# Output tiles of a decoder layer: four stores a tile for eight, and the first three residuals added later

## The chip, the core and the metric

One NeuronCore of a Trainium2 chip runs the whole program. The metric is the device time of one execution, in microseconds (us). Engines: PE (TensorE, matrix products), DVE (VectorE), ACT (ScalarE), POOL (GpSimd) and SP (SyncE); here SP issues nearly all transfers, and each of its issues takes time on its queue. Every engine works through its own program in order and waits on semaphores.

## The reference, cut to what matters

One layer of a hybrid decoder on 512 prompt positions and 8 single new tokens (520 columns in all), width 2048, float32:

```
h   = rms_norm(x, norm_g)
u, gp, q, k, v, ga = split(h @ w_in)                # 2048 x 6144
mix = [ pool_mix(u) * silu(gp) ; dilated_attention(q, k, v) * silu(ga) ]
x   = x + mix @ w_out                               # 2048 x 2048
y   = rms_norm(x, final_norm_g)
```

What is at stake here is the last part: the product with `w_out`, the residual `x +`, and the final norm, whose mean square runs over all 2048 channels of a row.

## The kernel before, in words

Every float32 operand is split into a high part (ACT) and a low part (DVE), and a product is made of three matmuls. The input projection and attention fill `IN_CHUNKS` = 144 steps; the output stage follows, and "step n" below counts from its start. It makes 16 output tiles `d` of 128 channels each, transposed (channels on partitions):

- Tiles 0 to 2 (`WOVEN`) are woven with the end of attention, by whole chunks of `w_out` (`chunk`). They are done at steps 6, 7 and 8 (`done_at`).
- Tiles 3 to 12 go in five pairs ("duos"). A duo needs fewer products than two plain tiles, with sums of weights made on DVE (`weight_sum`: s1 to s4). Its ten kinds of weight units (w11, s1, s2, std1x, std1y, s3, w12, s4, w22, std2x, and std2y, which PE takes a step into the next duo) are split by ACT and DVE into a ring of six (`unit_hi_of`, `unit_lo_of`) and used by PE (`unit`, line 1030). ACT copies intermediate sums out of PSUM (`snapshot`, L1374; `take_c21`, L1380) and DVE adds up the results (`meet`, L2108). A duo has six steps k = 0 to 5, duo p begins at step 9 + 6p. PE waits for the snapshots, for meets, and for the split units.
- Tile 13 is plain, and tiles 14 and 15 are made in two halves (`half_chunk`, L898, and `row_chunk`, L909); the halves of 14 and 15 are turned by PE (`turn_half`, L916) after ACT has copied them out (`half_evict`, L1322).

What happens to a finished tile d of 0 to 13, with its steps in the kernel before:

1. DVE turns it in blocks of 32 x 32 into one of three buffers `y_sq[d % 3]` (`turn_out`, L1998 to L2000, or `turn_both`, L2115 and L2116), and so releases `yt_done`.
2. SP stores it to a scratch in DRAM (`send_tile`, at step done + 2): four blocks of 32 partitions, for each one transfer of the prompt's part (L633, 64 KB) and one of the eight samples (L635, 1 KB, to a scratch of its own), so eight issues a tile. Together with a load, this makes the transpose complete.
3. SP loads it back as rows (`load_rows`, done + 4, L641 and L643, two issues) after waiting for the stores of that buffer (`y_st`).
4. SP loads the residual and the gain of the final norm into one of three buffers `x_res[d % 3]` (`load_res`, three issues, L648, L650, L651): tiles 0, 1 and 2 all at step 8, tile e of 3 and more at done(e - 3) + 7, after `scale_y` has released the buffer.
5. DVE adds the residual (`add_res`, done + 5, L2014 and L2017), ACT squares and sums the rows (`y_square`, the same step, five instructions of L1333), DVE applies the gain (`scale_y`, done + 6, L2026 and L2027).

What sets the order around the change is written out by hand: for each engine a loop over steps. Within a step SP issues first the weight loads of the duo (`load_duo`, with its waits for a free raw buffer), then `send_tile`, `load_rows` and `load_res`. ACT: first the copies out of PSUM (`duo_early`), then the splits, then further snapshots (`duo_late`), last `y_square`. DVE: low parts, weight sums, `duo_out` (meets, `turn_both`), `add_res`, last `scale_y`. In the steps that matter:

| step | duo, k | SP loads of weights | split into the ring | ACT copies out of PSUM | DVE beside it |
|---|---|---|---|---|---|
| 10 | 0, 1 | a(1), std2x(0) | std1y, s3 | w11's copy at 9, s1's at 10 | |
| 11 | 0, 2 | b(1), std2y(0) | w12, s4, w22 | s2's copy | |
| 12 | 0, 3 | c(1), e(1) | std2x | | |
| 13 | 0, 4 | std1x(1) | w11(1), std2y(0) | s3's copy first | sum s1(1), which needs b(1) and c(1) |
| 14 | 0, 5 | std1y(1) | s1(1) | | sum s2(1), three meets, `turn_both(3)` |
| 15 | 1, 0 | | s2(1), std1x(1) | w11(1)'s copy | sum s3(1) |
| 16 | 1, 1 | a(2), std2x(1) | std1y(1), s3(1) | c21's copy first, s1(1)'s copy last | sum s4(1), fourth meet |

PE begins duo 1 (w11(1)) when the second meet of step 14 is done, and std1x(1) when ACT has made s1(1)'s copy of step 16.

Of the kernel before, what the change touches and what calls it, by code (L numbers as in the profile page):

```python
# [37 lines left out]
Y_ST = 32 * SQS  # L38
# [102 lines left out]
def layer_step(nc, x_prompt, x_sample, state_pool, cache_k, cache_v, norm_g, w_in, pool_w,  # L141
               pool_scale, w_out, final_g, consts, y_prompt, y_sample, pool_state_p, k_win_p,
               v_win_p, pool_state_s, k_new, v_new):
    with ExitStack() as ctx:
# [37 lines left out]
        y_dram = nc.dram_tensor("y_scratch", [KT - 2, SEQ, P], F32, kind="Internal").ap()  # L182
        ys_dram = nc.dram_tensor("ys_scratch", [KT - 2, NB, P], F32, kind="Internal").ap()
# [341 lines left out]

        def duo_banks(p):

            a, b = (pj[0][0], pj[1][0]) if p % 2 == 0 else (pj[1][0], pj[0][0])
            return {"a": a, "b": b, "c": pj[0][1], "d": pj[1][1]}
# [14 lines left out]
        def _(sp):  # L544
# [82 lines left out]
            def send_tile(d):  # L627
                src = y_sq[d % 3]
                sp.wait_ge(yt_done, d + 1)
                rows = y_dram[d].rearrange("(c r) x -> r c x", r=SQ)  # L630
                for a in range(SQS):
                    own = slice(SQ * a, SQ * a + SQ)
                    sp.dma_start(rows[:, :, own], src[own, 0:SEQ].rearrange(  # L633
                        "p (c x) -> p c x", x=SQ)).then_inc(y_st[d % 3], 16)
                    sp.dma_start(ys_dram[d][:, own],  # L635
                                 src[SQ * a:SQ * a + NB, SEQ:SEQ + SQ]).then_inc(y_st[d % 3], 16)

            def load_rows(d):
                cols = slice(P * d, P * d + P)
                sp.wait_ge(y_st[d % 3], Y_ST * (d // 3 + 1))  # L640
                sp.dma_start(y[:, :, cols],  # L641
                             y_dram[d].rearrange("(t p) x -> p t x", p=P)).then_inc(y_in[d % 3], 16)
                sp.dma_start(y_s[0:NB, cols], ys_dram[d]).then_inc(y_in[d % 3], 16)  # L643
# [47 lines left out]
            for step in range(STEPS):  # L691
# [59 lines left out]
                if n == 8:  # L751
                    sp.wait_ge(m_split, len(SPLIT_ORDER) + 2)
                    sp.wait_ge(m_split, len(SPLIT_ORDER))
                    sp.wait_ge(kv_st, KV_ST * PAIRS)
                    for e in range(3):
                        load_res(e)
                if n >= 0:
                    for e in range(KT - 2):
                        if step == done_at(e) + 2:
                            send_tile(e)  # L760
                        if step == done_at(e) + 4:
                            if e == 0:
                                sp.wait_ge(m_split, len(SPLIT_ORDER) + 4)
                            load_rows(e)
                    for e in range(3, KT):
                        if step == done_at(e - 3) + 7:
                            sp.wait_ge(y_scaled, e - 2)
                            load_res(e)
            for e in range(3, KT):
                if done_at(e - 3) + 7 >= STEPS:  # L770
                    sp.wait_ge(y_scaled, e - 2)
                    load_res(e)
# [23 lines left out]
            for s, n in ((kv_st, KV_ST // 16 * PAIRS), (kn_st, PAIRS), (vn_st, PAIRS),  # L796
                         (us_st, SQS * PAIRS), (up_st, SQS * PAIRS), (hist_st, 1),
                         (pmix_st, len(RELOADED)), (stg_st, 2 * len(STAGED)),
                         *((y_st[q], 2 * SQS * ((KT - q) // 3)) for q in range(3)),
# [320 lines left out]
        def _(act):  # L1120
# [278 lines left out]
            for step in range(STEPS):  # L1399
# [47 lines left out]
                for d in range(KT - 2):  # L1447
                    if step == done_at(d) + 5:
                        y_square(d)
# [86 lines left out]
        def _(dve):  # L1536
# [607 lines left out]
            for step in range(STEPS):  # L2144
# [11 lines left out]
                for d in range(KT - 2):  # L2156
                    if step == done_at(d) + 1 and (d < WOVEN or d >= SOLO):
                        turn_out(d)
                    if step == done_at(d) + 5:
                        add_res(d)  # L2160
# [35 lines left out]
                for d in range(KT - 2):  # L2196
                    if step == done_at(d) + 6:
# [120 lines left out]
```

## Time and profile before

| | |
|---|---|
| median of 3 runs | 860.71 us (859.15 to 860.98) |
| the profiled execution | 861.1 us, of which the span of the trace is 859.2 us |
| PE busy | 831.3 us (97% of the span), 6765 matmuls |
| DVE busy | 607.7 us (71%) |
| ACT busy | 396.1 us (46%) |
| stores of tiles (L633, L635) | 56 of 64 KB and 56 of 1 KB |
| mean granted TensorE clock | 0.987 |

The profile is one execution. Busy time counts an instruction from its start to its end. Matmuls overlap in the pipeline (each is shown with 0.28 us and the next starts 0.12 us later at full clock), so idle time of PE is read from the marks "[idle before <-releaser]", not from the busy share. "PEclk" is the clock that PE was granted: 1.00 is 2.4 GHz, 0.50 is 1.2 GHz.

### The profile page before, as it was taken

The page shows a single profiled execution, that of the slowest core. Times are in us where ns is not written, and L with a number is a line of the kernel's source. Part 1 is how long each engine was busy: PE and PEld are TensorE (multiplying, and loading weights), DVE is VectorE, ACT ScalarE, POOL GpSimd, SP SyncE. Part 2 cuts the span into 40 slices and gives each one's busy share as a digit, 9 for nine tenths or more (in the row PEclk, how much of TensorE's full clock was granted, in tenths as well). Part 3 has the DMA queues.
Part 4 walks back from the last instruction along what each step waited for, and adds up shares of the span by engine and source line. Part 5 has one row for each costly group of instructions (what it writes and reads, how often), then busy time and mean ns, then how long its engine had stood idle before and what let it go on. Part 6 is the DMA issues. An engine that isn't in the chain of part 4 may idle for free.

```text
span 859.2 us, 17511 instructions
## 1 busy us (share of the span) xinstructions
PE 831.3 (97%) x6765; PEld 823.6 (96%) x6765; DVE 607.7 (71%) x1305; ACT 396.1 (46%) x875; POOL 60.8 (7%) x116
## 2 busy tenths in 40 slices
PE   9999999999999999999999999999999969999965
PEld 8999999999999999999999999999999969999965
DVE  4646884796678569747966785688888945777535
ACT  5745535423543454354345425543552545555333
POOL 2001000200010020001000110100001000000000
PEclk9999999999999999999999999999999989999978
DMA  8566356436534753564376357535776666665745
GB/s 285 151 175 153 96 130 178 114 110 180 148 100 119 195 125 96 161 173 121 94 176 158 86 154 199 127 96 129 176 231 231 151 165 151 170 178 139 189 112 200
DMA packets 275084, 131.53 MB, mean 153 GB/s; under 512 B 69536, under 2 KB 268640, under 8 KB 274976
## 3 DMA queue, kind: packets, MB, share of 16 engines
q1 hardware_dynamic: 270392, 122.90, 53.7%
q0 software_dynamic: 4608, 7.50, 2.6%
q8 instruction: 54, 0.88, 0.5%
q14 instruction: 30, 0.25, 0.1%
HBM read 110.32 MB, written 18.92 MB: 150 GB/s over the span
## 4 chain that ended last, share of the span: by engine, by line
PE 80%; DVE 9%; SPq 3%; ACT 3%; DMA 2%; issue 2%; DVEq 0%; ACTq 0%
PE pj L872 59%; PE pj L1030 9%; PE ps_t L916 2%; DMA out<-arena 1%; PE ps_o L960 1%; PE ps_s L931 1%; PE ps_s L929 1%; PE ps_o L958 1%; SPq L597 1%; DVE w_lo L1555 1%; PE pj L898 1%; PE ps_s L977 1%; PE ps_t L977 1%; ACT arena L1333 1%; PE ps_s L810 1%
## 5 line engine op out<-in xcount | busy, mean ns | idle before, releaser
L872 PE MATMUL pj<-mov_hi,w_hi 128*128 128x260 f32 (+1 forms) x1600 | 328.8, 287 | 0.3 <-DVE mov_lo L1576 0.3
L872 PE MATMUL pj<-mov_hi,w_lo 128*128 128x260 f32 (+1 forms) x1600 | 322.0, 283 | 0.0
L872 PE MATMUL pj<-mov_lo,w_hi 128*128 128x260 f32 (+1 forms) x1600 | 321.5, 282 | 0.0
L872 PEld LDWEIGHTS pj<-mov_hi,w_hi 128*128 128x128 f32 x1600 | 246.6, 189 | 0.9 <-issue 0.7
L872 PEld LDWEIGHTS pj<-mov_lo,w_hi 128*128 128x128 f32 x1600 | 246.7, 188 | 0.0
L872 PEld LDWEIGHTS pj<-mov_hi,w_lo 128*128 128x128 f32 x1600 | 246.4, 188 | 0.0
L1138 ACT ACTIVATE w_hi<-w_raw 128x640 fp32r<-128x640 f32 (+1 forms) x157 | 121.4, 773 | 208.4 <-PE pj L872 178.4
L1555 DVE TENSOR_TENSOR w_lo<-w_raw,w_hi 128x640 fp32r<-128x640 f32 (+1 forms) x157 | 135.6, 864 | 64.3 <-ACT w_hi L1138 63.9
L1198 ACT ACTIVATE parts<-ps_t 128x128 fp32r<-128x128 f32 (+1 forms) x64 | 26.2, 435 | 80.1 <-PE ps_t L916 78.1
L1646 DVE TENSOR_TENSOR parts<-ps_t,parts 128x128 fp32r<-128x128 f32 (+1 forms) x64 | 29.7, 485 | 46.5 <-ACT parts L1198 46.4
L1593 DVE SCALAR_TENSOR_TENSOR arena<-pj,rstd_bc 128x260 f32<-128x260 f32 (+2 forms) x104 | 37.0, 400 | 12.4 <-PE pj L872 10.6
L1182 ACT ACTIVATE arena<-arena,stat 128x128 f32<-128x128 f32 (+1 forms) x64 | 35.8, 560 | 19.4 <-DVE stat L1632 18.7
L1030 PE MATMUL pj<-mov_hi,w_hi 128*128 128x260 f32 x144 | 41.8, 290 | 1.9 <-DVE arena L2108 1.2
L1632 DVE CUSTOM_DVE_ANT_0 arena<-ps_s,arena 128x128 f32<-128x128 f32 (+1 forms) x64 | 29.7, 483 | 17.5 <-PE ps_s L931 17.5
L1190 ACT ACTIVATE arena<-arena,stat 128x128 f32<-128x128 f32 (+1 forms) x64 | 34.2, 558 | 15.7 <-DVE stat L1640 15.7
L1030 PE MATMUL pj<-mov_lo,w_hi 128*128 128x260 f32 x144 | 41.2, 286 | 0.0
L1030 PE MATMUL pj<-mov_hi,w_lo 128*128 128x260 f32 x144 | 41.0, 285 | 0.0
L1333 ACT ACTIVATE arena<-arena 128x128 f32<-128x128 f32 (+1 forms) x70 | 21.7, 310 | 35.9 <-DVE arena L2017 34.1
L916 PE MATMUL ps_t<-tab,arena 128*128 128x128 f32 x162 | 26.0, 275 | 7.3 <-ACT arena L1322 6.6
L1030 PEld LDWEIGHTS pj<-mov_hi,w_hi 128*128 128x128 f32 x144 | 27.7, 192 | 3.0 <-DVE arena L2108 2.0
L1706 DVE TENSOR_TENSOR arena<-arena 128x128 f32<-128x128 f32 (+3 forms) x48 | 28.9, 601 | 1.6
L916 PEld LDWEIGHTS ps_t<-tab,arena 128*128 128x128 f32 x162 | 19.6, 142 | 10.0 <-ACT arena L1322 6.8
(270 smaller groups left out, 1292.1 us busy)
## 6 DMA issues: line engine op xcount, KB each, us to landing
w_raw<-in_w_in SPq DMA_DIRECT2D x96, 320.0 KB, 3.5
w_raw<-in_w_in SPq DMA_DIRECT2D x48, 384.0 KB, 3.7
arena<-in_cache_k_win SPq DMA_DIRECT2D x16, 384.0 KB
arena<-in_cache_v_win SPq DMA_DIRECT2D x16, 384.0 KB
w_raw<-in_w_out SPq DMA_DIRECT2D x26, 192.0 KB, 2.7
arena<-in_cache_k_win SPq DMA_DIRECT2D x8, 512.0 KB
arena<-in_cache_v_win SPq DMA_DIRECT2D x8, 512.0 KB
arena<-in_x_prompt SPq DMA_DIRECT2D x16, 256.0 KB
```

The source lines that it names most:

```text
L872: mm = pe.matmul(dst[h][:, 0:own.stop - own.start], w, m[:, k, own], start=(k == 0 and i == 0), stop=(c == 2 and k == KT - 1 and i == 2))
L916: return pe.transpose(dst, src, ident[0:n, 0:n])
L1030: mm = pe.matmul(dst, w[:, own], m(k), start=(at in first and k == 0 and i == 0), stop=(at in last and k == KQ - 1 and i == 2), skip_group ...
L1138: act.activation(w_at(n)[0][:, 0:hi - lo, :], w_raw[:, n % SLOTS, 0:hi - lo, :], ACT.Copy).then_inc(w_hi_done, 1)
L1182: act.activation(pb_, pb_, ACT.Exp, scale=-1.0, bias=nmax[:, i:i + 1], accum_out=den[:, i:i + 1]).then_inc(exped, 1)
L1190: a = act.activation(pb_, pb_, ACT.Copy, scale=rden[:, i:i + 1])
L1333: act.activation(sq_junk[0:n, :], src, ACT.Square, accum_out=ss_y[0:n, t, d:d + 1]).then_inc(y_squared, 1)
L1555: dve.tensor_tensor(to_lo[:, 0:hi - lo, :], w_raw[:, n % SLOTS, 0:hi - lo, :], to_hi[:, 0:hi - lo, :].bitcast(F32), ALU.subtract).then_inc ...
L1593: o = dve.scalar_tensor_tensor(out=dst, in0=pj[a][h][:, c0:c1], scalar=scale, in1=rstd_bc[:, HT * h + c0:HT * h + c1], op0=ALU.mult, op1=A ...
L1632: dve.tensor_tensor_reduce(out=pbuf[r % 2][:, at:at + n], in0=ps_s[:, at:at + n], in1=nbias[:, SEQ - n:SEQ], scale=1.0, scalar=3e38, op0=A ...
L1646: o = dve.tensor_tensor(pt_lo[blk], ps_t[:, at:at + P * (i + 1)].rearrange("p (j x) -> p j x", j=i + 1), pt_hi[blk].bitcast(F32), ALU.subt ...
L1706: o = dve.tensor_tensor(out, vv[:, P * to:P * (to + n)], vv[:, P * other:P * (other + n)], ALU.add)
```

## The change

1. The scratch of the eight samples is gone. A tile's scratch in DRAM has 32 more rows, and a store takes all 544 columns of its block of 32 partitions: four issues a tile (68 KB each), and `Y_ST` counts 64 for 128. `load_rows` still issues two loads, both from the one scratch.
2. `load_res` of tiles 0, 1 and 2 moves from step 8 to steps 10, 11 and 12, with the waits for `m_split` and `kv_st`.
3. `load_rows` of tiles 0 to 2 moves from done + 4 to done + 5 (steps 11, 12, 13).
4. `add_res` and `y_square` of tiles 0 to 2 move from done + 5 to done + 7 (steps 13, 14, 15), `scale_y` from done + 6 to done + 8 (steps 14, 15, 16), and `load_res` of tiles 3 to 5 accordingly from steps 13, 14, 15 to 15, 16, 17. All other tiles keep their steps.

```diff
-Y_ST = 32 * SQS
+Y_ST = 16 * SQS
...
-        y_dram = nc.dram_tensor("y_scratch", [KT - 2, SEQ, P], F32, kind="Internal").ap()
-        ys_dram = nc.dram_tensor("ys_scratch", [KT - 2, NB, P], F32, kind="Internal").ap()
+        y_dram = nc.dram_tensor("y_scratch", [KT - 2, SEQ + SQ, P], F32, kind="Internal").ap()
...
+        def rows_at(d):
+            return done_at(d) + (5 if d < WOVEN else 4)
+        def added_at(d):
+            return done_at(d) + (7 if d < WOVEN else 5)
...
             def send_tile(d):
-                src = y_sq[d % 3]
                 sp.wait_ge(yt_done, d + 1)
                 rows = y_dram[d].rearrange("(c r) x -> r c x", r=SQ)
                 for a in range(SQS):
                     own = slice(SQ * a, SQ * a + SQ)
-                    sp.dma_start(rows[:, :, own], src[own, 0:SEQ].rearrange(
+                    sp.dma_start(rows[:, :, own], y_sq[d % 3][own, :].rearrange(
                         "p (c x) -> p c x", x=SQ)).then_inc(y_st[d % 3], 16)
-                    sp.dma_start(ys_dram[d][:, own],
-                                 src[SQ * a:SQ * a + NB, SEQ:SEQ + SQ]).then_inc(y_st[d % 3], 16)
...
             def load_rows(d):
...
                 sp.dma_start(y[:, :, cols],
-                             y_dram[d].rearrange("(t p) x -> p t x", p=P)).then_inc(y_in[d % 3], 16)
-                sp.dma_start(y_s[0:NB, cols], ys_dram[d]).then_inc(y_in[d % 3], 16)
+                             y_dram[d, 0:SEQ].rearrange("(t p) x -> p t x", p=P)).then_inc(y_in[d % 3], 16)
+                sp.dma_start(y_s[0:NB, cols], y_dram[d, SEQ:SEQ + NB]).then_inc(y_in[d % 3], 16)
...
-                if n == 8:
-                    sp.wait_ge(m_split, len(SPLIT_ORDER) + 2)
-                    sp.wait_ge(m_split, len(SPLIT_ORDER))
+                if n == 10:
+                    sp.wait_ge(m_split, len(SPLIT_ORDER) + 4)
                     sp.wait_ge(kv_st, KV_ST * PAIRS)
-                    for e in range(3):
-                        load_res(e)
+                    load_res(0)
+                if n in (11, 12):
+                    load_res(n - 10)
...
-                        if step == done_at(e) + 4:
-                            if e == 0:
-                                sp.wait_ge(m_split, len(SPLIT_ORDER) + 4)
+                        if step == rows_at(e):
                             load_rows(e)
                     for e in range(3, KT):
-                        if step == done_at(e - 3) + 7:
+                        if step == added_at(e - 3) + 2:
                             sp.wait_ge(y_scaled, e - 2)
                             load_res(e)
...
-                    if step == done_at(d) + 5:
+                    if step == added_at(d):
                         y_square(d)
...
-                    if step == done_at(d) + 5:
+                    if step == added_at(d):
                         add_res(d)
...
-                    if step == done_at(d) + 6:
+                    if step == added_at(d) + 1:
                         scale_y(d)
```

## Rows read from the trace of the kernel before

**Rows 1.** Waits of PE, 678 to 860 us: waiter <- releaser, us in total, times, longest

```profile
PE pj L1030 <- ACT tab L1374: 6.9, 1, 6.9
PE ps_t L916 <- ACT arena L1322: 6.6, 1, 6.6
```

**Rows 2.** Busy time by windows: PE, PEld, DVE, ACT, POOL, then PEclk, DMA share, GB/s

```profile
698.00:706.00 8.00, 1.09 (x7) 0.89 (x6) 2.48 (x6) 3.78 (x16) 0.00 (x0) 0.86 0.86 245
...
816.00:818.00 2.00, 2.00 (x19) 2.00 (x19) 1.42 (x5) 1.25 (x7) 0.00 (x0) 1.00 0.51 88
...
830.00:838.00 8.00, 7.20 (x37) 7.12 (x38) 3.10 (x8) 2.97 (x15) 0.00 (x0) 0.57 0.15 43
```

**Rows 3.** Timeline of PE, first stall: start, us, engine, line, operation, count [idle before <-releaser]

```profile
705.40 0.80 PE L1030 MATMUL pj<-parts,w_hi 128*128 128x260 f32 x2 [6.91 <-ACT tab L1374]
...
713.47 0.39 PE L1030 MATMUL pj<-mov_hi,w_hi 128*128 128x260 f32 x1 [1.19 <-DVE arena L2108]
...
720.75 0.28 PE L1030 MATMUL pj<-mov_hi,w_hi 128*128 128x260 f32 x1
```

**Rows 4.** Timeline of ACT around the first stall: squares L1333, copies L1374 and L1380, splits L1362

```profile
702.95 0.31 ACT L1333 ACTIVATE arena<-arena 128x128 f32<-128x128 f32 x1 [4.09 <-DVE arena L2017]
...
704.99 0.36 ACT L1374 ACTIVATE tab<-pj 128x260 f32<-128x260 f32 x1
...
710.67 0.62 ACT L1362 ACTIVATE parts<-w_raw 128x512 fp32r<-128x512 f32 x1
...
718.07 0.39 ACT L1380 ACTIVATE arena<-pj 128x260 f32<-128x260 f32 x1 [2.48 <-PE pj L1030]
...
719.51 0.39 ACT L1374 ACTIVATE rstd_bc<-pj 128x260 f32<-128x260 f32 x1
```

**Rows 5.** Timeline of DVE there: turn of tile 1, sum s3(0), adds of tiles 0 and 2, scale

```profile
685.17 0.17 DVE L2000 STREAM_TRANSPOSE arena<-pj 128x32 f32<-128x32 f32 x1
...
686.47 0.69 DVE L2101 TENSOR_TENSOR tab<-tab 128x512 f32<-128x512 f32 x1
...
695.28 0.69 DVE L2014 TENSOR_TENSOR arena<-arena 128x512 f32<-128x512 f32 x1 [3.56 <-DMA arena<-ys_scratch]
...
707.72 0.68 DVE L2014 TENSOR_TENSOR arena<-arena 128x512 f32<-128x512 f32 x1
...
714.51 0.65 DVE L2026 TENSOR_TENSOR arena<-arena 128x512 f32<-128x512 f32 x1
```

**Rows 6.** Timeline of SP's queue there: first residual load, first store, first rows

```profile
678.86 0.38 SPq L648 DMA_DIRECT2D arena<-in_x_prompt  x1
...
682.74 0.42 SPq L633 DMA_DIRECT2D y_scratch<-arena  x1
...
691.65 0.38 SPq L641 DMA_DIRECT2D arena<-y_scratch  x1
```

**Rows 7.** Chain that ended last, in order of time, tail: start, us, what

```profile
823.52 2.62 DMA w_raw<-in_w_out
...
830.80 0.69 PE ps_t L916 x2
...
831.70 6.02 PE pj L898 x30
837.72 2.14 PE pj L909 x18
```

**Rows 8.** Timeline of SP's queue, tail: stores of tiles 12, 13, weights, rows of 12

```profile
815.29 0.33 SPq L633 DMA_DIRECT2D y_scratch<-arena  x1
...
819.47 0.43 SPq L633 DMA_DIRECT2D y_scratch<-arena  x1
...
822.75 1.20 SPq L563 DMA_DIRECT2D w_raw<-in_w_out  x2
823.99 0.49 SPq L641 DMA_DIRECT2D arena<-y_scratch  x1
```

**Rows 9.** Timeline of DVE, tail: the add of tile 12

```profile
827.43 0.68 DVE L2014 TENSOR_TENSOR arena<-arena 128x512 f32<-128x512 f32 x1
```

More of the change, by code:

```diff
@@ L769, in _ @@
             for e in range(3, KT):
-                if done_at(e - 3) + 7 >= STEPS:
+                if added_at(e - 3) + 2 >= STEPS:
                     sp.wait_ge(y_scaled, e - 2)
@@ L798, in _ @@
                          (pmix_st, len(RELOADED)), (stg_st, 2 * len(STAGED)),
-                         *((y_st[q], 2 * SQS * ((KT - q) // 3)) for q in range(3)),
+                         *((y_st[q], SQS * ((KT - q) // 3)) for q in range(3)),
                          *((y_in[q], 2 * ((KT - q) // 3)) for q in range(3))):
```

## The prediction

> **What bounds the kernel now.** I read the page's shares first: PE is busy nearly all the span, so only stretches in which PE stands still can give anything back. The view of who waited for whom then names them, and behind the attention steps it shows two waits of PE that matter: 6.9 us for a copy by ACT (L1374), and 6.6 us for ACT's copy of tile 14 (L1322) [rows 1]. The change touches both places. Everything between them is PE work with no listed wait above 1.2 us, so a shorter queue of SP there is worth nothing.
>
> *First stall.* On PE's timeline w22(0) starts at 705.40 after 6.91 us of idle time, w11(1) at 713.47 after another 1.19 us, and std1x(1) at 720.75 [rows 3]. What PE waits for at 705.40 is the copy of s3(0), which ACT makes at 704.99; in ACT's order it stands behind the square of tile 1, and that square had waited 4.09 us for DVE's add [rows 4]. The adds wait for transfers: the add of tile 0 sat idle 3.56 us until its rows landed at 695.28 [rows 5], and those rows had been issued only at 691.65, behind nine residual issues from 678.86 on and sixteen store issues from 682.74 on [rows 6]. So DVE and ACT, in order, hold PE's copies and weights behind work whose result nobody needs yet.
>
> *Second stall.* PE restarts at 830.80 [rows 7]. ACT's copy of tile 14 stands behind the square of tile 12, and that behind DVE's add of tile 12 at 827.43 [rows 9]. DVE reaches the add after splitting the last weights of tile 15, and these landed at 826.14 [rows 7], having been issued at 822.75 behind the stores of tiles 12 and 13 [rows 8].
>
> Both stalls are followed by slow matmuls: PEclk is 0.86 in the stretch of the first, and 0.57 behind the second, that is partly at the 1.2 GHz level [rows 2]. Behind the second, 30 matmuls take 6.02 us (0.20 each) where the next 18 take 2.14 us (0.119 each) [rows 7]: 30 x 0.081 = 2.4 us lost. Behind the first the slow matmuls cost nothing now, because w11(1) waits for a meet on DVE anyway [rows 3].
>
> **The change part by part.** Prices: a store issue costs SP 3.28 us / 8 = 0.41 us (819.47 to 822.75) [rows 8], a residual issue 3.88 / 9 = 0.43 us (678.86 to 682.74) [rows 6].
>
> *First stall, part by part.* Moving the first three adds and squares to steps 13 to 15 frees ACT to copy s3(0) as soon as PE has made it, so the 6.91 us go: PE runs on through w22(0) and std2x(0), 36 matmuls, which from 698.5 (705.40 less the idle time) end at about 698.5 + 36 x 0.119 = 702.8. What is late next is the work that was pushed back. In step 13 DVE's new order is low parts, sum s1(1), add 0; step 14 holds s1(1)'s split, sum s2(1), the meets that PE needs for w11(1), then add 1; step 15 holds the split of s2(1), add 2; step 16 the copy of s1(1) that PE needs for std1x(1).
>
> When can add 0 start? The store of tile 1 starts when its turn ends at 685.17 + 0.17 = 685.34; four issues end near 687.0. a(1) waits for the sum s3(0), 686.47 + 0.69 = 687.16 [rows 5]. From there sixteen issues stand before tile 0's rows (a 1, std2x 2, residual 3, store of tile 2 4, b 1, std2y 2, residual 3): 16 x 0.43 = 6.9, so rows(0) at 694.1 and c(1) at 695.0. Rows took 3.6 us from issue to the add (691.65 to 695.28) [rows 5, 6], weights 3.4 us (822.75 to 826.14) [rows 7, 8]. So rows(0) land at 697.7, c(1) at 698.4, the sum s1(1) of 0.69 us ends at 699.1: that is the earliest. The latest: three residual loads (0.97 MB) now share these microseconds, and at the 245 GB/s of [rows 2] they are 4 us of transfers, all of which could push c(1) back: 703.1. I take 700.0, nearer the early end, since the DMA share was 0.86 at worst there and eight store issues have left the queue.
>
> From add 0 to std1x(1), along the chain: add 2 (707.72) to the operation behind `turn_both` (714.51) spans exactly add, square, s1's split, sum s2, three meets and the turn: 6.79 [rows 5]. Then add 1 with its square: 710.67 - 707.72 = 2.95 [rows 4, 5]. Then the split of s2(1) by ACT, 0.62, and three DVE operations of 0.69: 2.69. Then add 2 with its square, 2.95. Then ACT's copy of c21, two splits and the copy of s1(1), 718.07 to 719.51 + 0.39: 1.83 [rows 4]. Together 17.2, so std1x(1) at 717.2 for 720.75: a gain of 3.5 us; with the ends, 0.4 to 4.4. It is not 8: the stall moves into duo 1. On the way w11(1) starts 713.47 - 707.72 = 5.75 behind add 0, at 705.75, after 3.0 us of idle time; 60 matmuls later, at 712.9, PE stands another 4.3 us.
>
> *Clock there.* The trace shows a fall behind 6.91 us of idle time and none behind 1.19 us [rows 3]; 3.0 and 4.3 lie between. A fall at the first costs nothing, the second wait absorbs 2.4 us; a fall at the second costs about 2.4 us. I take none, the nearer case for 3.0 and an even one for 4.3, and keep 0 to 2.4.
>
> *Second stall.* Two tiles' stores save 8 x 0.41 = 3.28 us on SP ahead of the last weights and of rows(12): issued at 819.5 and 820.7 [rows 8]. The weights land at 826.14 - 3.28 = 822.9, both splits (826.14 to 827.43, 1.3 us) end at 824.2; rows(12) with 3.6 us land at 824.3. So add 12 starts at 824.3 for 827.43, and PE at 827.7 for 830.80: 3.1 us, at most 3.28, and 2 if the rows take one longer. PE's idle time is then 6.6 - 3.1 = 3.5 us. Whether the clock still falls is again between the rows; I take that it doesn't, 3.5 lying nearer to 1.19 than to 6.6, which gives back the 2.4 us of above. What follows (row halves, norms, stores of the output) hangs on PE and moves with it.
>
> *A rule against the change.* SP issues stores without a pause from 815.29 to 818.4 while the DMA engines are busy half of the time (0.51 in 816 to 818) [rows 2, 8]. The Trainium skill says in "DMA: Bandwidth & Descriptors", section "Issuing engines are not separate DMA queues", that the sequencer's time to start a DMA is usually small relative to the DMA itself. By that rule fewer issues would gain nothing at the end; the row speaks for the queue being what is late, and the measurement would decide.
>
> *Costed at nothing:* the more bytes of the sample part (544 for 520 columns, 5%, on DMA engines that are half idle); the new wait for `m_split` at step 10 (released in DVE's order before the turn at 685.17; behind it are only residual 0 and the weights); the residuals of tiles 3 to 5, which now wait for scales of steps 14 to 16 with the weights of duo 2 behind them in SP's queue. Those weights are split from step 19 on; the cover is two steps of 30 matmuls (7 us), and each microsecond over it is one lost. The stores of tiles 3 to 11: PE has no wait there to give back.
>
> *Sum:* 3.5 + 3.1 + 2.4 = 9.0 us. The profiled execution has 861.1 (span 859.2): 852.1. It lies 0.4 above the median of the runs, 860.7, so 851.7.
>
> **The rivals.**
> - *The clock falls in duo 1* (wait of 4.3 us): 2.4 less gained, 854.1. For it: a fall behind 6.9; against: none behind 1.2.
> - *The clock still falls behind tile 14* (wait of 3.5 us): 854.1. *Both:* 856.5.
> - *The stores' issues were hidden anyway* (the transfers, not SP, are late at the end): only 3.5 gained, 857.2. For it: the bytes are the same; against: the half-idle DMA engines.
> - *More:* add 0 at its earliest and stalls of some tenths in the duos gone: 849 to 850.
> - *Same:* add 0 at its latest, the clock falls twice: 0.4 - 2.4 + 3.1, about 860.
> - *Slower:* the moved residual loads hold rows(0) and c(1) back. Each microsecond beyond 700.0 moves add 0, and through the chain of 17.2 us std1x(1), by one. With both clock falls (4.2 gained) it decides from 704.2 on; c(1) landing at 706, some 11 us after its issue, would give 700.0 + 6.7 for add 0 and 863.2. Against it: 0.97 MB is 4 us of transfers, not 8.
>
> **How the numbers follow.** Chances: forecast 0.49 (851.7; its own range 850 to 853), clock in duo 1 0.14, clock behind tile 14 0.14, both 0.08, issues hidden 0.04, more 0.02, same 0.04, slower 0.05. The first four with the early end of add 0 make 849.0 to 856.8, which leaves out less than 2 in 10. Faster by over 0.2% (1.7 us, about what a measurement can tell from no change): 0.91; within: 0.04; slower: 0.05.
>
> **What would show it.** In the new trace: no wait of PE for the copy of s3(0); w11(1) near 705.8 and std1x(1) near 717.2, the latter waiting for L1374; add 0 near 700 behind the sum s1(1) (L2101); four L633 a tile and no L635; add 12 some 3.1 us earlier against PE's last matmul before the stall, which shrinks to 3.5 us; PEclk near 1.00 behind it. I am wrong if duo 1 doesn't wait at all (then the squares were not in the way) or the rows land as late as before although issued earlier.

## The result and the profile after

The changed kernel takes 857.07 us (median of 15 runs, 855.24 to 859.36), the kernel before 860.98 beside it (15 runs, 859.15 to 863.91): a ratio of 0.995, 95% interval 0.9938 to 0.9963. It is 0.5% or 3.9 us faster; forecast were 9.0 us. The span of the profiled execution went from 859.2 to 855.2 us. Line numbers shift by 2 to 7 (a store is L639, `load_rows` L645 and L647, the adds L2016, the meets L2110).

First, who waited for whom on PE, 678 to 860 us: waiter <- releaser, us in total, times, longest. It answers [rows 1].

```profile
PE pj L1032 <- DVE arena L2110: 5.6, 2, 5.1
PE ps_t L918 <- ACT arena L1324: 5.2, 1, 5.2
```

The wait for the copy of s3(0) (6.9 us, L1374) is gone, and a wait of 5.1 us for a meet by DVE has come, with one of 1.4 us for which the view names no releaser; the wait of the tail went from 6.6 to 5.2 us. The timeline of PE (start, us, engine, line, operation, count, and in brackets the idle time before it and what ended it) shows where; the first row, std1x(0), is the point from which I measure below.

```profile
688.26 0.36 PE L1032 MATMUL pj<-mov_hi,w_hi 128*128 128x260 f32 x1 [0.41 <-DVE arena L2002]
...
707.97 0.59 PE L1032 MATMUL pj<-mov_hi,w_hi 128*128 128x260 f32 x1 [5.09 <-DVE arena L2110]
...
719.11 0.36 PE L1032 MATMUL pj<-mov_hi,w_hi 128*128 128x260 f32 x1 [1.38 <-issue]
...
828.35 0.69 PE L918 MATMUL ps_t<-tab,arena 128*128 128x128 f32 x2 [5.19 <-ACT arena L1324]
```

The wait of 5.09 us stands before w11(1), that of 1.38 before std1x(1); against [rows 3], std1x(1) comes 1.6 us earlier. ACT's copy of s1(1) (L1376, 0.36 us from 718.65) ends just before std1x(1), which is the copy that the forecast had it wait for. A third new wait, of 0.47 us for a meet, stands before w11(2) at 734.18. The copy that PE had waited for is made at once (timeline of ACT, for [rows 4]):

```profile
695.73 0.39 ACT L1376 ACTIVATE tab<-pj 128x260 f32<-128x260 f32 x1 [2.23 <-PE pj L1032]
```

DVE's sum s1(1), the add of tile 0 behind it, and in the tail the add of tile 12 (for [rows 5, 9]):

```profile
701.61 0.69 DVE L2103 TENSOR_TENSOR w_raw<-tab,extra 128x512 f32<-128x512 f32 x1 [1.91 <-DMA extra<-in_w_out]
...
702.22 0.68 DVE L2016 TENSOR_TENSOR arena<-arena 128x512 f32<-128x512 f32 x1
...
824.98 0.69 DVE L2016 TENSOR_TENSOR arena<-arena 128x512 f32<-128x512 f32 x1
```

SP's queue (first issue, us until the last of the group is issued, line, transfer, issues) for [rows 6, 8]: a(1), the last issue of residual 0, the store of tile 2, rows(0), c(1); then in the tail the store of tile 12, the store of tile 13, the last weights, rows(12).

```profile
687.44 0.53 SPq L661 DMA_DIRECT2D tab<-in_w_out  x1
...
690.02 1.52 SPq L655 DMA_DIRECT2D arena<-in_final_norm_g  x1
691.58 2.06 SPq L639 DMA_DIRECT2D y_scratch<-arena  x4
...
696.66 0.42 SPq L645 DMA_DIRECT2D arena<-y_scratch  x1
...
697.58 0.89 SPq L661 DMA_DIRECT2D extra<-in_w_out  x2
...
814.26 1.97 SPq L639 DMA_DIRECT2D y_scratch<-arena  x4
...
817.41 2.23 SPq L639 DMA_DIRECT2D y_scratch<-arena  x4
819.69 1.01 SPq L570 DMA_DIRECT2D w_raw<-in_w_out  x2
820.74 1.55 SPq L645 DMA_DIRECT2D arena<-y_scratch  x1
```

A store of four issues takes 1.97 to 2.23 us of the queue, 0.49 to 0.56 each; the eight before took 3.18 and 3.28 [rows 8]. The clock, in windows as [rows 2] (PE, PEld, DVE, ACT, POOL busy, then PEclk, DMA share, GB/s):

```profile
706.00:714.00 8.00, 6.04 (x31) 6.04 (x32) 6.01 (x14) 3.33 (x13) 0.00 (x0) 0.57 0.49 116
822.00:830.00 8.00, 2.81 (x18) 2.51 (x17) 3.26 (x7) 4.12 (x18) 0.00 (x0) 0.74 0.41 119
830.00:838.00 8.00, 8.00 (x59) 7.98 (x59) 2.42 (x9) 1.59 (x7) 0.00 (x0) 0.84 0.14 41
```

PEclk is 0.57 behind the wait at w11(1), and 0.74 and 0.84 around the wait of the tail: some of the matmuls behind both waits ran at the 1.2 GHz level. The chain that ended last (start, us, what) has the matmuls behind the tail's wait, for [rows 7]:

```profile
829.25 5.21 PE pj L900 x30
```

The thirty take 5.21 us for 6.02 before.

To compare traces I measure from the start of std1x(0), which lies up to 2.7 us apart from one trace to the next (686.82 to 689.54). All of it is read from the timelines of PE, one trace of each kernel; "tail" is the first chunk of tile 14, "restart" the matmul behind the tail's wait, in us from std1x(0):

| kernel | w11(1) | std1x(1) | tail | idle time there | restart |
|---|---|---|---|---|---|
| before | 25.3 | 32.6 | 127.9 | 6.60 | 142.6 |
| changed | 19.7 | 30.9 | 126.8 | 5.19 | 140.1 |
| stores only | 22.0 | no wait | 124.7 | 5.16 | 138.0 |
| moves only | 22.0 | 33.2 | 129.2 | 6.40 | 143.7 |
| stores and adds, loads not moved | 17.6 | 28.7 | 124.2 | 5.01 | 137.3 |

The rows of PE for it, that the other fences don't show: std1x(0) and the tail in the kernel before, then the tail in the changed kernel, then in the one with the stores only.

```profile
688.19 0.36 PE L1030 MATMUL pj<-mov_hi,w_hi 128*128 128x260 f32 x1 [0.42 <-DVE arena L2000]
...
816.06 0.28 PE L898 MATMUL pj<-mov_hi,parts 128*128 128x264 f32 x1
```

```profile
815.02 0.28 PE L900 MATMUL pj<-mov_hi,parts 128*128 128x264 f32 x1
```

```profile
814.10 0.28 PE L901 MATMUL pj<-mov_hi,parts 128*128 128x264 f32 x1
```

Kernels further down repeat the code of the changed kernel, or of "stores only", up to the tail, and so show how far that point can be trusted: it is 126.5 to 126.8 us in three traces of the change's code and 124.4 to 125.7 in three of the stores alone. By one trace of each, the 4.0 us of span lie: 1.1 up to the tail, 1.4 in its wait (13.3 us from tail to restart for 14.7), 0.8 in the slow matmuls behind it, and the remaining 0.7 in the output stage.

### The profile page after: what moved, and what is told of

Read it like the earlier page. It is cut to its first block, busy times and chain, and to the rows that moved or that the text cites. A ratio compares the mean times of both kernels' runs of the same rounds, so it can differ in the third digit from the quotient of the medians.

```text
span 855.2 us, 17454 instructions
## 1 busy us (share of the span) xinstructions
PE 830.3 (97%) x6765; PEld 822.5 (96%) x6765; DVE 607.6 (71%) x1305; ACT 395.8 (46%) x875; POOL 60.8 (7%) x116
## 4 chain that ended last, share of the span: by engine, by line
PE 83%; DVE 6%; DMA 3%; ACT 3%; SPq 3%; issue 2%; DVEq 0%; ACTq 0%
PE pj L874 63%; PE pj L1032 7%; PE ps_t L918 2%; DMA out<-arena 1%; PE ps_o L962 1%; PE ps_s L933 1%; PE ps_s L931 1%; PE ps_o L960 1%; ACT arena L1335 1%; DMA arena<-y_scratch 1%; PE ps_s L979 1%; PE ps_t L979 1%; SPq L639 1%; PE pj L900 1%; PE ps_s L812 1%
## 5 line engine op out<-in xcount | busy, mean ns | idle before, releaser
L1192 ACT ACTIVATE arena<-arena,stat 128x128 f32<-128x128 f32 (+1 forms) x64 | 34.2, 558 | 15.9 <-DVE stat L1642 15.8
L1032 PE MATMUL pj<-mov_hi,parts 128*128 128x260 f32 x152 | 30.0, 290 | 0.2
```

The source lines that it names most:

```text
L1032: mm = pe.matmul(dst, w[:, own], m(k), start=(at in first and k == 0 and i == 0), stop=(at in last and k == KQ - 1 and i == 2), skip_group ...
L1192: a = act.activation(pb_, pb_, ACT.Copy, scale=rden[:, i:i + 1])
```

## The experiments

**The two parts alone.** The stores merged, with the loads and adds of tiles 0 to 2 where they were (against the changed kernel):

```diff
 def rows_at(d):
-    return done_at(d) + (5 if d < WOVEN else 4)
+    return done_at(d) + 4
 def added_at(d):
-    return done_at(d) + (7 if d < WOVEN else 5)
+    return done_at(d) + 5
...
-if n == 10:
-    sp.wait_ge(m_split, len(SPLIT_ORDER) + 4)
+if n == 8:
+    sp.wait_ge(m_split, len(SPLIT_ORDER) + 2)
     sp.wait_ge(kv_st, KV_ST * PAIRS)
-    load_res(0)
-if n in (11, 12):
-    load_res(n - 10)
+    for e in range(3):
+        load_res(e)
...
     if step == rows_at(e):
+        if e == 0:
+            sp.wait_ge(m_split, len(SPLIT_ORDER) + 4)
         load_rows(e)
```

> Only the first part of the change: four stores a tile for eight; residuals, rows and adds of tiles 0 to 2 stand at the steps of the kernel before. Theory S (the gain comes from the stores): rows(1), issued at 697.7 before, are issued some 4 us earlier, because three tiles' stores lie ahead of them (1.2 us saved for each) and nothing else moved in between; w11(1) follows 11.4 us behind the add of tile 1, so near 709 for 713.5, and std1x(1) near 716.5, earlier than the 719.1 of the changed kernel. With the tail's 2 to 3 us the whole is at 853 to 856, no slower than the changed kernel. Theory L (the gain comes from the later adds): the first stall stays as before (6.9 us behind the copy of s3(0)), only the tail's 1.4 us of stall and about 1 us of clock are gained: 858 to 859.

855.54 us, ratio 0.9935 (0.9915 to 0.9955). Its timeline of PE:

```profile
689.39 0.36 PE L1033 MATMUL pj<-mov_hi,w_hi 128*128 128x260 f32 x1 [0.42 <-DVE arena L2003]
...
703.35 0.80 PE L1033 MATMUL pj<-parts,w_hi 128*128 128x260 f32 x2 [3.67 <-ACT tab L1377]
...
711.41 0.39 PE L1033 MATMUL pj<-mov_hi,w_hi 128*128 128x260 f32 x1 [0.85 <-DVE arena L2111]
...
827.40 0.69 PE L919 MATMUL ps_t<-tab,arena 128*128 128x128 f32 x2 [5.16 <-ACT arena L1325]
```

The wait for the copy of s3(0) is still there, 3.67 us for 6.91, and w11(1) starts 22.0 us behind std1x(0) for 25.3. That copy stands behind the square and the add of tile 1, and these need the rows of tile 1 to be loaded. SP's queue, in the kernel before and here:

```profile
697.69 0.49 SPq L641 DMA_DIRECT2D arena<-y_scratch  x1
```

```profile
695.81 0.48 SPq L645 DMA_DIRECT2D arena<-y_scratch  x1
```

These rows go out 6.4 us behind std1x(0) for 9.5. So fewer store issues alone, standing ahead of the first rows, bring this place forward by 3.3 us, as much as I had expected of the moves. And the moves alone, with eight store issues a tile:

```diff
-Y_ST = 16 * SQS
+Y_ST = 32 * SQS
...
-sp.dma_start(rows[:, :, own], y_sq[d % 3][own, :].rearrange(
+sp.dma_start(rows[:, :, own], src[own, 0:SEQ].rearrange(
     "p (c x) -> p c x", x=SQ)).then_inc(y_st[d % 3], 16)
+sp.dma_start(ys_dram[d][:, own],
+             src[SQ * a:SQ * a + NB, SEQ:SEQ + SQ]).then_inc(y_st[d % 3], 16)
...
```

> Only the other part: residuals, rows and adds of tiles 0 to 2 at the steps of the changed kernel, eight stores a tile as before. Theory S: two more tiles' stores lie ahead of rows(0) and c(1) than in the changed kernel, 1.2 us each, so the add of tile 0 moves from 702.2 to 704 to 705 and std1x(1) to 721 to 722, at or behind the 720.75 of before; the tail is as before. Whole: 860 to 862, no gain. Theory L: std1x(1) stays near 719 to 720, whole 858.5 to 859.5, that is at least half of the gain of the changed kernel.

861.05 us, ratio 0.9999 (0.9986 to 1.0013): nothing. On PE the old wait is gone and a longer one stands before w11(1):

```profile
710.04 0.58 PE L1036 MATMUL pj<-mov_hi,w_hi 128*128 128x260 f32 x1 [7.42 <-DVE arena L2114]
...
721.18 0.36 PE L1036 MATMUL pj<-mov_hi,w_hi 128*128 128x260 f32 x1 [2.13 <-issue]
```

std1x(1) is 33.2 us behind std1x(0), for 32.6 before. The moves change which wait PE stands in, not when it ends.

**What a store costs SP.** The kernel before, with the 1 KB stores of the samples issued by GpSimd instead of SP:

```diff
-sp.dma_start(ys_dram[d][:, own],
-             src[SQ * a:SQ * a + NB, SEQ:SEQ + SQ]).then_inc(y_st[d % 3], 16)
...
 sp.wait_ge(y_st[d % 3], Y_ST * (d // 3 + 1))
+sp.wait_ge(ys_st[d % 3], YS_0[d % 3] + Y_ST * (d // 3 + 1))
...
+for d in range(KT - 2):
+    pool.wait_ge(yt_done, d + 1)
+    for a in range(SQS):
+        pool.dma_start(ys_dram[d][:, SQ * a:SQ * a + SQ],
+                       y_sq[d % 3][SQ * a:SQ * a + NB, SEQ:SEQ + SQ]
+                       ).then_inc(ys_st[d % 3], 16)
...
```

> The kernel before with the four 1 KB stores of a tile's samples issued by GpSimd; SP keeps the four 64 KB stores. It measures the price of an issue. Theory I (an issue costs SP a fixed time of 0.33 to 0.41 us): four 64 KB stores take 1.5 to 1.6 us of SP's queue. Theory D (a store of many 128-byte pieces holds the queue until it is taken, whatever comes next): four take 1.9 to 2.0 us, 0.5 each, as the 68 KB stores of the changed kernel do. The whole by theory S is then near that of the stores-only kernel, 853 to 857, unless the sample stores by GpSimd land late; by theory I 0.5 to 1 us less than that one.

855.4 us, ratio 0.9934 (0.9916 to 0.9952), as good as the merged stores. SP's queue in the tail:

```profile
812.24 1.98 SPq L635 DMA_DIRECT2D y_scratch<-arena  x4
...
815.40 2.42 SPq L635 DMA_DIRECT2D y_scratch<-arena  x4
```

The 64 KB store that was recorded with 0.33 us when a sample store stood behind it [rows 8] takes 0.50 us when the next is another 64 KB store. So the eight issues were not eight times 0.41: the two stores with what stands before the next transfer take 2.02 and 2.46 us for 3.18 and 3.28, and taking the four sample issues away is worth 0.8 to 1.2 us a tile, not 1.64. The bytes and the transfers are the same, only SP issues fewer of them, and PE's wait in the tail is 5.5 us for 6.6. What sets the 0.50 us (its 512 pieces of 128 bytes, or its bytes) was not tried.

**Adds two steps later still**, on the changed kernel, to free w11(1) of the add:

```diff
-return done_at(d) + (7 if d < WOVEN else 5)
+return done_at(d) + (9 if d < WOVEN else 5)
```

> The changed kernel with adds and squares of tiles 0 to 2 two more steps later (15 to 17, scales 16 to 18, residuals of tiles 3 to 5 at 17 to 19). Theory A (in the changed kernel the add and the square of tile 0 stand in the way of s1(1)'s split and so of the meets and w11(1)): w11(1) starts 2.9 us earlier than 707.97, near 705, its wait 2 to 2.5 us for 5.1, while the copy of s1(1) at step 16 then stands behind two squares; std1x(1) at 715 to 718 for 719.1. Whole 0 to 3 us faster than the changed kernel, 854 to 857. Theory W (c(1), landed at 701.6, is what holds duo 1, the add only follows it): w11(1) stays within 0.8 us of 707.97 and the whole within 1 us of 857.

857.69 us, ratio 0.9962 (0.9948 to 0.9975): no better than the changed kernel. w11(1) is 17.0 us behind std1x(0) for 19.7, and a wait of 4.20 us has come later, for the copy of s3(1) behind a square:

```profile
705.03 0.39 PE L1032 MATMUL pj<-mov_hi,w_hi 128*128 128x260 f32 x1 [2.41 <-DVE arena L2110]
...
728.28 0.80 PE L1032 MATMUL pj<-parts,w_hi 128*128 128x260 f32 x2 [4.20 <-ACT tab L1376]
```

The same exchange, one duo on.

**Where the residuals are loaded.** On the changed kernel, residuals 0 and 1 behind the store of tile 0, residual 2 behind the rows of tile 1:

```diff
+if n == 8:
+    sp.wait_ge(m_split, len(SPLIT_ORDER) + 2)
+    sp.wait_ge(kv_st, KV_ST * PAIRS)
+    send_tile(0)
+    load_res(0)
+    load_res(1)
 if n == 10:
     sp.wait_ge(m_split, len(SPLIT_ORDER) + 4)
-    sp.wait_ge(kv_st, KV_ST * PAIRS)
-    load_res(0)
-if n in (11, 12):
-    load_res(n - 10)
...
-if step == done_at(e) + 2:
+if e > 0 and step == done_at(e) + 2:
     send_tile(e)
...
     load_rows(e)
+    if e == 1:
+        load_res(2)
```

> The changed kernel, with residuals 0 and 1 issued right behind the store of tile 0, where SP's queue stands idle before the turn of tile 1, and residual 2 behind the rows of tile 1; adds, squares and scales stay where the change put them. Theory Q (the moved residual loads held the rows of tile 0 and the second weight group back, by their issues on SP and their bytes): the second weight group is issued near 693.8 for 697.58, add 0 starts at 698 to 699 for 702.22, the unit matmul of duo 1 at about 704 for 707.97, and the next chunk at 715 to 716 for 719.11; the whole is some 3 us faster than the changed kernel, about 854. Rival M (the DMA engines are full in these microseconds, whatever the order of the issues): the weights land where they did, add 0 stays near 702 and the time near 857.

856.88 us, ratio 0.9955 (0.9939 to 0.9971): not told apart from the changed kernel. SP's store of tile 2, the add of tile 0 on DVE, and the window of a(1)'s transfers:

```profile
688.68 3.42 SPq L639 DMA_DIRECT2D y_scratch<-arena  x4
```

```profile
699.98 0.68 DVE L2020 TENSOR_TENSOR arena<-arena 128x512 f32<-128x512 f32 x1
```

```profile
686.00:690.00 4.00, 3.58 (x30) 3.39 (x29) 3.90 (x9) 2.87 (x6) 0.00 (x0) 1.00 1.01 222
```

Measured from std1x(0) (687.20 here), add 0 comes at 12.8 us for 14.0, a third of the 3 to 4 us expected. Six issues fewer stand ahead of c(1), and it is issued 7.5 us behind std1x(0) (at 694.72) for 9.3; but the add follows that issue after 5.3 us for 4.6, while the DMA engines are busy for the whole of 686 to 690 (1.01). That is the rival's side, though not all of it: an earlier place before the turn of tile 0 does more, as the next kernel shows. The store of tile 2 takes 3.42 us for 2.06, but that is no sign of the moved loads: two other traces of the change's code have 3.03 and 3.00 there, because one long issue, of which more below, falls into it.

Merged stores and later adds, but all loads of tiles 0 to 2 where the kernel before has them (against "stores only"):

```diff
 def added_at(d):
-    return done_at(d) + 5
+    return done_at(d) + (7 if d < WOVEN else 5)
```

> The changed kernel, with the residuals of tiles 0 to 2 and the rows of these tiles loaded where the kernel before loads them; only the adds, squares and scales stay two steps later, and the stores merged. Theory W (the move exchanges one wait for another: PE's wait for the copy of s3(0) becomes a wait of w11(1) for add 0, which stands behind the sum s1(1) and so behind the second weight group; where the residuals are loaded matters little): no wait for the copy of s3(0); the second weight group is issued some 2 us earlier than in the changed kernel, add 0 at 700 to 701, w11(1) at 706, std1x(1) at 717 to 718, and the time near 855.5, that of the merged stores alone. Rival (the forecast's step was right and only the moved loads spoiled it): std1x(1) at 715 to 716 and a time near 853.

854.13 us, ratio 0.9932 (0.9919 to 0.9944). DVE's sum s1(1) and add 0, then PE:

```profile
698.97 0.69 DVE L2104 TENSOR_TENSOR w_raw<-tab,extra 128x512 f32<-128x512 f32 x1 [0.34 <-DMA extra<-in_w_out]
...
699.58 0.68 DVE L2017 TENSOR_TENSOR arena<-arena 128x512 f32<-128x512 f32 x1
```

```profile
687.77 0.36 PE L1033 MATMUL pj<-mov_hi,w_hi 128*128 128x260 f32 x1 [0.42 <-DVE arena L2003]
...
705.33 0.39 PE L1033 MATMUL pj<-mov_hi,w_hi 128*128 128x260 f32 x1 [2.96 <-DVE arena L2111]
...
716.47 0.35 PE L1033 MATMUL pj<-mov_hi,w_hi 128*128 128x260 f32 x1 [3.67 <-issue]
```

With std1x(0) put at 688.26 as in the changed kernel, 0.49 later, add 0 comes at 700.1, w11(1) at 705.8, std1x(1) at 717.0. The forecast had 700.0, 705.75 and 717.2. So the chain was right and the loads were not: where the change puts them they cost add 0 2.1 us. The ratio is that of the stores alone all the same, as theory W said. std1x(1) waits 3.67 us for its copies, and PEclk is 0.79 in 714 to 722.

**The tail's order.** On the changed kernel, the store of tile 13 one step later, behind the last weights and rows(12):

```diff
-if step == done_at(e) + 2:
+if step == done_at(e) + (3 if e == SOLO else 2):
     send_tile(e)
```

> The changed kernel, with the store of tile 13 issued one step later, behind the last weights of tile 15 and the rows of tile 12; nothing else is moved. Theory T (at the tail the four issues of that store, 2.2 us of SP's queue, hold the last weights and through them add 12 and the copy of tile 14): the weights are issued near 817.4 for 819.69, add 12 starts near 823 for 824.98, PE restarts about 2 us earlier with an idle time of about 3.2 us for 5.19. The time falls by about 2 us to 855, by 1 more if the clock then holds. Rival: the weights' transfers or the buffer that they go into are late, not the issue; then add 12 stays within 0.5 us and the time near 857.

854.39 us, ratio 0.9918 (0.9903 to 0.9933), 2.8 us better than the changed kernel (by the ratios, 0.0032 of 861). SP's queue (weights, rows(12), then the store of tile 13), the add of tile 12, and PE:

```profile
816.06 2.05 SPq L570 DMA_DIRECT2D w_raw<-in_w_out  x4
818.16 0.49 SPq L645 DMA_DIRECT2D arena<-y_scratch  x1
...
819.14 2.63 SPq L639 DMA_DIRECT2D y_scratch<-arena  x4
```

```profile
822.89 0.68 DVE L2016 TENSOR_TENSOR arena<-arena 128x512 f32<-128x512 f32 x1
```

```profile
826.27 0.49 PE L918 MATMUL ps_t<-tab,arena 128*128 128x128 f32 x2 [3.33 <-ACT arena L1324]
```

rows(12) go out at 818.16 for 820.74, add 12 starts 2.1 us earlier, and the idle time is 3.33 us for 5.19. The issues of that one store stood in the way; the clock fell behind 3.33 us too (PEclk 0.79 in 826 to 834).

**The price of the clock.** On the changed kernel, 36 matmuls in the wait of the tail:

```diff
 if c == 0 and d == KT - 1:
+    for _ in range(36):
+        pe.matmul(out_bank(d)[1][:, 0:HP], mov_hi[:, 0, 0:P],
+                  mov_hi[:, 0, HP:2 * HP], start=True, stop=True)
     turn_half(KT - 2)
```

> The changed kernel, with 36 matmuls added on PE in the tail, between the first chunk of tile 15 and the turn of tile 14; they fill the wait of 5.2 us and write a bank that the next real matmul overwrites, so that nothing is computed by them. Theory C (the fall of the clock behind the idle time costs what its slow matmuls show): the granted clock stays near 1.00 in 822:838 for 0.74 and 0.84, the matmuls behind the wait take 0.12 us at once, and the time falls by about 2 us to 855. Rival: the output stage behind it waits for its transfers, not for PE, and the time stays near 857.

854.73 us, ratio 0.9923 (0.9910 to 0.9937), 2.3 us better. The added matmuls (one row) with the restart, and the window around them:

```profile
822.88 4.47 PE L1114 MATMUL pj<-mov_hi 128*128 128x256 f32 x36
828.41 0.44 PE L918 MATMUL ps_t<-tab,arena 128*128 128x128 f32 x2 [1.05 <-ACT arena L1327]
```

```profile
822.00:838.00 16.00, 14.95 (x126) 14.70 (x125) 7.03 (x23) 6.07 (x26) 0.00 (x0) 1.00 0.28 81
```

The restart is where it was (140.0 us from std1x(0) for 140.1), PEclk is 1.00 throughout, and from the restart to PE's last matmul it takes 15.9 us for 17.8: the fall costs 1.9 us here, all of it on the path.

**Together.** Merged stores with the loads and adds of before, the store of tile 13 behind the weights, 36 matmuls in the tail (the edits above):

> Only the merged stores of the change (residuals, rows, adds of tiles 0 to 2 at the steps of the kernel before), with the store of tile 13 behind the last weights and the rows of tile 12, and 36 matmuls in the wait before the turn of tile 14 as above. If the price of the tail's order and that of the clock add to what the stores alone gave (855.5), the time is about 851.5 to 852.5. If they are hidden behind each other or behind the output's transfers, 854 to 855.5. In the first duos nothing changes: idle of about 3.7 us before the unit matmul of duo 0's second tile.

851.75 us, ratio 0.9886 (0.9868 to 0.9903), in the range expected, 4.2 us better than the stores alone by the ratios. PE has no wait in the tail any more. With fillers in the first duo's two waits as well:

```diff
+def fill(n):
+    pe.wait_ge(yt_done, 3)
+    for _ in range(n):
+        pe.matmul(ps_o[:, 0:HP], mov_hi[:, 0, 0:P],
+                  mov_hi[:, 0, HP:2 * HP], start=True, stop=True)
...
 if k == 0:
     if p < DUOS:
+        if p == 1:
+            fill(30)
...
 if k == 5:
+    if p == 0:
+        fill(30)
```

> The kernel with the stores merged, the store of tile 13 behind the last weights and 36 matmuls in the wait of the tail, and now also 30 matmuls on PE before w22(0) and 30 before w11(1), in the two waits of the first duo that end at 701.46 and 709.53; they write a bank that nobody reads between. Theory C: the clock stays near 1.00 in 698:714 for 0.81 and 0.76; what the slow matmuls cost before w11(1) is taken up by its wait, what they cost behind it (16 of them 0.1 us longer, 1.6 us) is gained: about 850.2 for 851.75. Rival: the chain on DVE and ACT, not PE, sets the next steps too, or the added matmuls end later than the waits that they stand in; then 851.5 to 853.

852.18 us, ratio 0.9904 (0.9886 to 0.9922): no gain. PE, the second group of fillers and what stands behind it:

```profile
707.93 3.75 PE L1056 MATMUL ps_o<-mov_hi 128*128 128x256 f32 x30
711.59 0.39 PE L1033 MATMUL pj<-mov_hi,w_hi 128*128 128x260 f32 x1
...
734.17 0.39 PE L1033 MATMUL pj<-mov_hi,w_hi 128*128 128x260 f32 x1 [0.67 <-DVE arena L2124]
```

PEclk is 1.00 there, and w11(1) starts 22.05 us behind std1x(0) (689.54) for 21.99 without fillers. It runs at full clock from there, but the tail is reached 125.9 us behind std1x(0) for 125.7. Without fillers some 16 matmuls behind w11(1) take 0.22 us for 0.12, 1.6 us in all; of that, 0.67 went into the new wait at w11(2), another wait for a meet stands at w11(4) (0.63 us at 779.11, for 0.22 without fillers), and where the rest went isn't shown. That the slow matmuls cost nothing can't be said either: the same kernel without fillers, traced once more below, kept its clock at w11(1) (behind 0.72 us, with w11(1) at 22.1) and reached the tail at 124.4, 1.3 us earlier. Why PE waits longer for DVE's meets with the fillers, these runs don't show.

And with the adds two steps later, beside the same kernel without, on one chip:

> The kernel with the stores merged, the store of tile 13 behind the last weights and 36 matmuls in the wait of the tail (851.75 in its run), and now also the adds, squares and scales of tiles 0 to 2 two steps later; their loads stay where the kernel before has them. The move alone exchanged PE's wait for the copy of s3(0) for one at std1x(1); measured from the first matmul of std1x(0), the tail's first chunk began at 124.2 us with it and at 124.7 without it. So nothing or at most 0.5 us is expected: 851.3 to 851.8 if the chain of adds and sums paces the duos either way; 850 or less if the move of the adds is worth something once the tail no longer holds.

> The kernel that was fastest so far once more (stores merged, store of tile 13 behind the last weights, 36 matmuls in the wait of the tail), beside the one with the adds two steps later, on the same chip: 851.7 as before, a ratio of 0.9886.

850.15 us, ratio 0.9892 (0.9878 to 0.9906), and 850.42, ratio 0.9898 (0.9883 to 0.9913). Both times lie over 1 us below what was expected, but the kernel before has 859.54 beside them for 861.54, and the ratio of the second agrees with its first run (0.9886). Moving the adds is worth nothing that these runs can tell: PE waits 3.77 us at w11(1) and 2.18 at std1x(1) with it, 3.77 at w22(0) and 0.72 at w11(1) without. The best version keeps only the merged stores of the change and adds the tail's order and its filler: 0.989, 1.1% faster than before, some 0.6% faster than the changed kernel.

## Why the prediction was wrong

It had the direction and the places; it was 5.4 us too fast, and its range ended 0.3 us below the median. The steps that failed are the price of SP's issues, in the first duos and in the tail; the gain of the first stall, put down to the moves alone; and the clock behind tile 14, taken to hold. By its steps:

- *The copy of s3(0) is free and 36 matmuls run on:* right. The copy is made when PE has made s3(0), at 695.73.
- *What is late next, the chain of 17.2 us from add 0 to std1x(1), w11(1) 5.75 behind add 0:* right. Measured 16.9 and 5.75.
- *Add 0 at 700.0:* wrong, 702.2; it lay inside its bounds (699.1 to 703.1), and I took the wrong end. The term that failed is "16 x 0.43 = 6.9 us" for the issues from a(1) to rows(0): they took 9.2 (687.44 to 696.66). Of the 2.3 us, 1.1 are one long issue (the last of residual 0, 1.52 us), 0.7 the six loads of weights (3.3 us for 2.6), 0.4 the store. The long issue could have been foreseen, since the queue of the kernel before has one in the same stretch, 0.45 us behind a(1), which a price from 678.86 to 682.74 leaves out:

```profile
689.61 1.41 SPq L657 DMA_DIRECT2D w_raw<-in_w_out  x1
```

With the loads unmoved, add 0 came at 700.1.
- *The gain of the first stall, 3.5:* 1.6 at std1x(1) and 1.1 at the tail; a new wait of 0.47 at w11(2) takes most of the difference. This was more than a size: I gave the whole of it to the moves and none to the stores, which stand ahead of the same rows. The stores alone reach the tail 3.2 us earlier, the moves alone not earlier (129.2 for 127.9), the change 1.1. The moves take most of it back, because residuals 0 and 1 go into SP's queue and onto the DMA engines ahead of c(1); adds moved with the loads left alone reach the tail 3.7 us earlier. The traces agree on this, also the repeated ones (126.5 to 126.8 with the change's code for 124.4 to 125.7 with the stores alone), while the ratios of the three (0.9935, 0.9950, 0.9932) overlap in their intervals.
- *Store issues, 0.41 each:* mis-sized. The two stores of the tail save 2.2 us on SP (2.0 + 2.3 for 3.2 + 3.3, each from its first issue to what follows), not 3.28. Their weights were issued 2.0 us earlier against PE but took 3.9 us from issue (819.69) to ACT's split (823.60) for 3.4, add 12 came 1.4 earlier, and the wait fell by 1.4 for 3.1 forecast. The Trainium skill's rule that I had set against the row ("DMA: Bandwidth & Descriptors", section "Issuing engines are not separate DMA queues": the sequencer's time to start a DMA is usually small relative to the DMA itself) isn't contradicted as it stands: a store's issue takes 0.5 us and the store 2.0 us from issue to landing (median in the changed kernel). What I had drawn from it, that fewer issues would gain nothing at the end, doesn't hold: with the same transfers and only the sample issues taken off SP, PE's wait there fell from 6.6 to 5.5 us.
- *No fall of the clock behind the tail's wait, 2.4 us:* wrong. The wait stayed at 5.2 us, and the clock fell as it did behind 3.3 us with the other order, which speaks against the 3.5 that I had forecast as well. The change got 0.8 back, and the fall still costs 1.9.
- *A fall in duo 1 costs nothing at w11(1):* right. It fell behind 5.09 us, and std1x(1) then still waited 1.38 us.
- *Costed at nothing:* the remaining stores, the 544 columns and the residuals of tiles 3 to 5 show no wait of PE above 0.5 us; what the 0.47 us at w11(2) come from wasn't tried.

Sum as it went: 1.1 + 1.4 + 0.8 + 0.7 (output stage, not looked into) = 4.0 for 3.5 + 3.1 + 2.4. The rival that came nearest by its number is "both", the clock falling at both places, with 856.5. That was luck: its fall in duo 1 was to cost 2.4 us behind the wait at std1x(1), where the clock held, and the 0.6 us between it and 857.07 hide two terms that were 2 us off each and an output stage that I had left at nothing.

## What to carry to other kernels

When two parts of a change act on the same queue, price each part alone at that queue's worst place before adding them: here one part gave some 3 us there, and the other took about 2 of it back by moving its loads into the same stretch. Read the price of an issue in the stretch where it will stand, the longest issue there included, not in a quiet one. Moving work behind a stall only pays if the chain that it starts ends before the stall did; look for the next wait and its end, not for the wait that goes. At the end of a kernel, look at the order in one queue first: putting one store behind the last weights gave 2.8 us, more than the fewer issues in the same queue.

## What the runs showed of the hardware

- A 64 KB store in pieces of 128 bytes occupies SP's queue for 0.50 us if another follows at once, but is recorded with 0.33 us if a 1 KB store follows, which then adds only 0.2 to 0.3 us: 3.18 and 3.28 us for four pairs, 1.98 and 2.42 for four stores. The length of one issue's record isn't its price.
- In every trace one issue within about 3 us behind a(1) takes 1.0 to 1.8 us, whatever it transfers: a load of weights in the kernel before (1.41 us), the gain in the changed kernel (1.52), a block of the store of tile 2 with the stores only (1.41) and in two more traces of the change's code (1.37 and 1.35). A busy DMA doesn't explain it by itself: the gain of residual 1 is issued in 0.36 us at 696.26, where the DMA share is 0.83 (694 to 697), that of residual 0 in 1.52 us at a share of 0.76 (690 to 692). What such an issue waits for isn't shown.
- The granted clock fell to the 1.2 GHz level in or behind every idle time of PE of 3.3 us and more in these duos and tails (matmuls at 0.22 us for 0.12). Between 1.9 and 3.0 us the length doesn't settle it: it fell behind 1.96 us (stores with tail and filler, w11(1)), 2.18 (the same with later adds, std1x(1)) and 2.41 (adds two steps later still, w11(1)), and it held behind 1.96 (samples issued by GpSimd, w11(1)), 2.13 (moves only, std1x(1)), 2.43 (store of tile 13 moved, std1x(1)) and 2.96 (stores and adds, w11(1), PEclk 1.00 to 712). Nor does an earlier fall: behind 2.41 us it fell although PEclk had been 1.00 from 676 on, and behind the second 1.96 it held although the engine had been on the low level 4 us before. No run was made on it. Matmuls that compute nothing, put in the wait, kept the clock at 1.00.
